# Three-per-block RMS norms: squares of seven norms summed over chunks on GpSimd, one ones-product in place of eight

### What does this kernel compute?

```python
def rms_norm(x, g):
    xf = x.astype(jnp.float32)
    y = xf * lax.rsqrt(jnp.mean(xf * xf, axis=-1, keepdims=True) + NORM_EPS)
    return (y * g.astype(jnp.float32)).astype(x.dtype)
...
        h = h + y @ w_out[l]
        m = rms_norm(h, mlp_norm[l]) @ w_up[l]
        h = h + jnp.square(jax.nn.relu(m)) @ w_down[l]
        gate = jax.nn.sigmoid((rms_norm(h, ple_norm[l]) @ w_ple_gate[l]).astype(jnp.float32)).astype(h.dtype)
        h = h + gate * (p[l] @ w_ple_proj[l])
    return rms_norm(h, final_norm)
```

### What does the change do?

For all three norms of blocks 0 and 1 and norm 0 of block 2 (seven of the twelve), GpSimd squares each chunk in fp32 and adds it to an fp32 sum; the last addition writes the sum of the eight chunks in bf16, and TensorE runs one product with ones. Each addition waits for the square before it. Fp32 tiles for this lie where `sqh` lies. The planned cost of these units falls from 1.72 to 0.22, so that all units of the three windows are spread anew over the same pairs. The other five norms are as before.

```diff
+def added(tb, k):
+    return tb < 2 or (tb == 2 and k == 0)
+
+def squares_until(tb, k):
+    return sum(1 if added(t_, k) else 8 for t_ in range(tb + 1))
...
-    costs_ = [u_[1] if u_[0] == "gap" else COST[u_[0]] for u_ in us_]
+    costs_ = [u_[1] if u_[0] == "gap" else 0.22 if u_[0] == "hssq" and added(*u_[1:]) else COST[u_[0]] for u_ in us_]
...
     hb_ = G.take("hb", 8 * 512, BF16)
+    sq_at = G.at
     sq_h = G.take("sqh", 8 * 512, BF16)
+    sum_h = T(nc, "sumh", 512, F32, sq_at)
+    sq_n = [T(nc, f"sqn{i}", 512, F32, sq_at + 2048 + i * 2048) for i in range(2)]
+    sum_b = T(nc, "sumb", 512, BF16, sq_at + 6144)
...
             def h_sq(tb, d, k):
+                if added(tb, k):
+                    h_ = H[tb % 2].c(d * 512, (d + 1) * 512)
+                    if d == 0:
+                        q.on(square(sum_h.full(), h_))
+                        return
+                    q.on(square(sq_n[d % 2].full(), h_))
+                    e.wait_ge(q.sem, q.n)
+                    if d < 7:
+                        q.on(e.tensor_tensor(out=sum_h.full(), in0=sum_h.full(), in1=sq_n[d % 2].full(), op=ALU.add))
+                    else:
+                        e.tensor_tensor(out=sum_b.full(), in0=sum_h.full(), in1=sq_n[d % 2].full(), op=ALU.add).then_inc(s_hs[k], 1)
+                    return
                 square(SQ_[tb].c(d * 512, (d + 1) * 512), H[tb % 2].c(d * 512, (d + 1) * 512)).then_inc(s_hs[k], 1)
...
             def hssq(tb, k):
                 u = ("hssq", tb, k)
                 bank_free(USE[u])
+                if added(tb, k):
+                    e.wait_ge(s_hs[k], squares_until(tb, k))
+                    mm(FB(u), ones.full(), sum_b.full(), True, True).then_inc(s_fp, 1)
+                    return
                 for d in range(8):
-                    e.wait_ge(s_hs[k], 8 * tb + d + 1)
+                    e.wait_ge(s_hs[k], squares_until(tb, k) - 7 + d)
                     i_ = mm(FB(u), ones.full(), SQ_[tb].c(d * 512, (d + 1) * 512), d == 0, d == 7)
                 i_.then_inc(s_fp, 1)
```

### What did one profiled run look like?

One profiled execution on the slowest core, in us unless ns is written; L12 is line 12 of the kernel. 1 busy time (PEld: TensorE's weight loads), 2 busy tenths in 40 slices (PEclk: granted clock), 3 DMA queues, 4 the chain that ended last, 5 costly groups with the idle time before them and its releaser, 6 DMA issues.

```text
span 1526.7 us, 20752 instructions; the slowest of 8 cores (1519.4 to 1526.7 us)
## 1 busy us (share of the span) xinstructions
PE 1306.9 (86%) x6208; PEld 528.2 (35%) x6208; DVE 651.5 (43%) x870; ACT 979.6 (64%) x1243; POOL 279.0 (18%) x315
## 2 busy tenths in 40 slices
PE   2799788746267778999999899999889999999995
PEld 1355443212012222333333333333333333344442
DVE  1588474688852223323123532312443322264316
ACT  4445644787899998776657777655778776534204
POOL 1455344111002201100111210001220001130014
PEclk9899899877589999999999999999999999999998
DMA  7624238999910060222321142422204232336441
GB/s 186 122 36 63 43 42 97 111 111 111 114 25 1 1 193 21 93 89 83 110 84 55 56 145 104 145 84 85 78 32 146 83 138 84 111 111 200 152 152 56
DMA packets 45160, 143.07 MB, mean 94 GB/s; under 512 B 13440, under 2 KB 22784, under 8 KB 34176
## 3 DMA queue, kind: packets, MB, share of 16 engines
q1 hardware_dynamic: 32480, 110.29, 21.1%
q0 software_dynamic: 12576, 31.46, 17.3%
HBM read 164.81 MB, written 29.36 MB: 127 GB/s over the span
## 4 chain that ended last, share of the span: by engine, by line
PE 65%; ACT 14%; DVE 8%; issue 8%; DMA 3%; POOL 1%; DVEq 0%; ACTq 0%; SPq 0%; POOLq 0%
PE ps L605 65%; ACT PT L905 8%; DMA xT<-xT 2%; ACT lr L905 1%; ACT L912 1%; DVE HF L1364 1%; DVE H L1195 1%; ACT la L905 1%; ACT li L905 1%; DVE li L1189 1%; POOL wbf L517 1%; DVE li L1195 1%; DMA wsq<-w_in 1%; DVE dg L1192 0%; DVE gz L1189 0%
## 5 line engine op out<-in xcount | busy, mean ns | idle before, releaser
L905 ACT ACTIVATE PT<-ps,misc 128x1024 bf16<-128x1024 f32 x512 | 538.0, 1112 | 116.4 <-PE ps L605 116.0
L605 PE MATMUL ps<-PT,VX 128*128 128x512 bf16 x1024 | 272.4, 389 | 7.1 <-DVE y L1399 7.1
L605 PE MATMUL ps<-QT,KT 64*128 64x512 bf16 x1024 | 173.3, 389 | 73.3 <-ACT PT L905 66.7
L605 PE MATMUL ps<-AT,ring 128*128 128x512 bf16 x1024 | 234.7, 382 | 0.0
L605 PE MATMUL ps<-hb,ring 128*128 128x512 bf16 x960 | 223.2, 379 | 1.0 <-DVE gz L1189 1.0
L1189 DVE TENSOR_TENSOR AT<-rl 128x512 bf16<-128x512 f32 x128 | 88.1, 690 | 229.2 <-ACT rl L905 229.2
L1189 DVE TENSOR_TENSOR gz<-ps,rr 128x512 f32<-128x512 f32 x64 | 44.3, 691 | 286.8 <-PE ps L605 284.7
L435 POOL TENSOR_TENSOR sqh<-H 128x512 bf16<-128x512 f32 x72 | 74.8, 1039 | 405.8 <-DVE H L1189 329.9
L605 PEld LDWEIGHTS ps<-AT,ring 128*128 128x128 bf16 x1024 | 100.9, 99 | 123.0 <-issue 3.9
L905 ACT ACTIVATE rl<-ps 128x512 f32<-128x512 f32 x128 | 76.3, 596 | 103.4 <-PE ps L605 98.8
L605 PEld LDWEIGHTS ps<-PT,VX 128*128 128x128 bf16 x1024 | 80.4, 98 | 164.9 <-issue 106.3
(11 more groups left out here) (124 smaller groups left out, 1373.8 us busy)
## 6 DMA issues: line engine op xcount, KB each, us to landing
ring<-wbf SPq DMA_DIRECT2D x80, 1024.0 KB, 4.8
wbf<-wst POOLq DMA_DIRECT2D x20, 1024.0 KB, 102.6
xT<-xT POOLq DMA_DIRECT2D x8, 1024.0 KB, 11.7
H<-xT SPq DMA_DIRECT2D x4, 2048.0 KB, 12.5
out<-H SPq DMA_DIRECT2D x24, 256.0 KB, 7.8
wsq<-w_in SPq DMA_DIRECT2D x8, 384.0 KB, 8.2
wsf<-w_in SPq DMA_DIRECT2D x8, 256.0 KB, 7.9
wsg<-w_in SPq DMA_DIRECT2D x8, 256.0 KB, 8.7
```

Source lines behind the costliest of these rows:

```text
L605: return e.matmul(out, lhsT=lhsT, rhs=rhs, start=start, stop=stop)
L905: return e.activation(out=out, in_=in_, func=func, **kw)
```

### What were the times without the change?

| | |
|---|---|
| time, median of 3 (lowest to highest) | 1529.06 us (1527.83 to 1529.92) |
| profiled execution: its time, its span | 1528.26 us, 1526.7 us |
| spans of the 8 cores | 1519.4 to 1526.7 us |
| TensorE busy over the span | 86% (6208 products) |
| ScalarE, VectorE, GpSimd busy over the span | 64%, 43%, 18% |
| share of TensorE in the chain that ended last | 65% |
| squares `sqh` on GpSimd | 72 of 1.04 us |

### What happened to the run time?

Change in run time: -0.39%.

The changed kernel took 1523.36 us against 1528.8 us, ratio 0.9961 (95% interval 0.9947 to 0.9974): about 6 us faster, where 4.8 us had been forecast. A second comparison gave 1523.6 against 1528.3 us, ratio 0.9967 (0.9956 to 0.9979).

The account below looks back on a forecast made before the run. TensorE was taken to bound the attention loop; -7.5 us (five norms), +2 us (norm 2, twice) and +0.7 us (shifted slots) gave -4.8 us, or 1524.3 us, with a range of 1519.5 to 1529.5.

Parts of the forecast that it names:

- TensorE bounds the loop: Attention loop: TensorE busy 247.18 of 260 us, 0.219 us a product, so seven products fewer save 1.5 us a norm.
- Norms 0 and 1 have room for the added latency: Five norms: sum at norm 1 there at about 810.0, just in time, norm 0 with more room; together -7.5 us.
- Norm 2 loses 1 us in each of two blocks: At block ends the single product waits until about 849.2: 1 us lost instead of 1.5 won, twice, +2 us.
- The additions find room on GpSimd: 49 additions at about 1.04 us each, like a square, go to GpSimd, which works 25.26 of 260 us.
- The new spread costs 0.7 us: Attention loop: slots shift so that ScalarE's exponentials are waited for, an allowance of +0.7 us.
- The strongest way to the other side: Rival: GpSimd's additions late in several norms, new spread costs more bank and exponential waits, 1532.5 us; slower 0.12.

### Why was the prediction near in its total and wrong in its parts?

**The main cause.** The measured gain is that of the new schedule: the lower planned cost of the norm units moved 82 of the 250 units spread over the attention pairs by one pair, and TensorE waits less for ScalarE's exponentials (15.3 us instead of 20.7 on core 0, over pairs 64 to 256 of the attention loop, called the loop here). With only that done and all eight products kept, the kernel took 1523.4 us against 1528.3 before, ratio 0.9967 (0.9954 to 0.998), as much as the whole change (0.9961 and 0.9967 in two comparisons). The saved products came on top, and the two norms at the ends of blocks took as much away. In steps, by medians of one comparison on one chip:

| kernel | time, us | step, us | step in the prediction |
|---|---|---|---|
| before | 1528.3 | | |
| new spread alone | 1523.4 | -4.9 | +0.7 |
| and one product in norms 0 and 1 (five norms) | 1519.0 | -4.4 | -7.5 |
| and one product in norm 2 of blocks 0 and 1 (the change) | 1523.6 | +4.6 | +2 |
| together | | -4.7 | -4.8 |

The total was right by luck: an error of 5.6 us in the spread and errors of 3.1 and 2.6 us in the norms cancelled. The ratios have intervals of about 2 us to either side, and so have the steps. They are also steps in one order. The sums on GpSimd with every unit in its old slot gave ratio 0.9982 (0.9971 to 0.9992), 2.8 us, where the same sums on top of the new spread gave nothing. Whether the two parts really hinder each other is not shown, as that difference is within the intervals of the ratios: TensorE's wait for the sum of norm 2 was 5.36 us with the new spread and 3.37 us with the old, but its whole time not busy in the loop grew by 5.6 us or more with the new and by 5.2 to 5.9 us with the old.

**TensorE bounds the loop: right.** With one product in the five norms that have room, TensorE's busy time on core 0 of the loop fell by 10.2 us (708.4 to 698.2 us) and its loop by 9.1 us (739.6 to 730.5). Part of that is the clock: TensorE's granted clock falls now and then for a moment, each time by the same amount, 1.7 us of full clock, and core 0 had two such drops in the one kernel and none in the other. On core 6, with two drops in both kernels, busy time fell by 6.8 us and the loop by 5.7 us, from 739.6 to 733.9. The 35 products were priced at 0.219 us, 7.7 us in all. That price is 260 us of span over 1185 products, idle time included, where the busy time is 0.209 us a product. It came out right for these products even so: eight took 1.89 us and one 0.38, so seven take 1.51 us. The time moved by only 4.4 us where 7.5 had been forecast, which is the most mis-sized term after the spread. It follows the slowest core, and there the loop went from 739.6 to 735.2 us, on cores with three drops where all cores had two.

**Norms 0 and 1 have room for the added latency: right.** At norm 1 TensorE waited 0.23 us for the sum. The forecast was that it would come just in time. At norm 0 it did not wait for it.

**Norm 2 loses 1 us in each of two blocks: right in sign, too small.** Against its eight products in the same slots, the single product cost 4.6 us in two blocks, 2.3 us in each. Three things were mis-sized or left out. (1) The addition was priced like the square, 1.04 us; the records show 1.27 us in 45 of 49 places and 1.52 us in the last two additions of each of the two blocks. (2) The last chunk was taken to come alone, as it did before; the new spread puts the updates of chunks 6 and 7 into one pair, and GpSimd then has a square, an addition, a square and an addition in a row, 842.19 to 847.56 us. TensorE's wait was 5.36 us, not 2.7; with the old spread it was 3.37 us. A part came back behind it, as the forecast allowed: TensorE's waits of 1.2 us for the squares of the attention norm went, and those for the scaled attention output (`yan`) fell from 3.6 to 1.7 us on core 0. (3) The clock was left out. TensorE stood from about 842.3 to 847.7, and the granted clock went from 1.00 to 0.50, that is from 2.4 to 1.2 GHz, and four products with V took 1.89 us instead of 1.04. Over all cores the loop of the changed kernel had four to seven drops where it had two to four before. The Trainium skill, "TensorE: Matmul & The Clock Gate", in the section "HAM oscillation — how this bites in real kernels", describes this for waits on DMA: TensorE is throttled in the wait and starts the next products cold. The trace agrees, with GpSimd as the one waited for: 0.62 and 0.50 in the 4 us of the wait from 844 us on, and 0.50 in the 2 us behind it.

**The additions find room on GpSimd: right on average, wrong at the end of a block.** GpSimd's busy time from 570 to 830 us was 47.90 us of 260, which says nothing of the moment when its result is the next thing needed. With the additions left out, and with them the sum over seven of the eight chunks, the kernel took 1515.5 us, 8.1 us less than the change, though VectorE's busy time differed by only 2.5 us; TensorE's wait at the end of block 0 was 2.76 us instead of 5.36. And when the norm-2 units were moved two pairs later, the kernel took 1521.2 us against 1531.4 before in that comparison (ratio 0.9934, 0.992 to 0.9949), but TensorE then waited 3.84 us for the squares of the attention norm, which stood behind the additions in GpSimd's queue. The wait belongs to GpSimd's order of work, not to the place of the product.

**The new spread costs 0.7 us: wrong in sign.** It was a small allowance for added waits, and none was counted. The windows are filled by a rounding rule, and with the lower total a third of the units in them fell into a neighbouring pair. In a pair with little or no other work TensorE soon has nothing left but attention and waits for ScalarE's exponentials. On core 0 these waits fell from 20.7 us in 35 places to 15.3 us in 23: 1.7 us behind two pairs that had been empty, 3.7 us behind six that had had one or two units. Against that stand 2.5 us of new waits for the last square of norm 2 and 0.7 us for the bf16 copy. That makes TensorE's time not busy 2.0 us shorter (33.2 to 31.2 us). The other 1.4 us of the 3.4 us that core 0's loop lost are in busy time, with the same products and two drops in both. A likely part of it is that a wait also lengthens the busy time: four score products in one go are 0.61 us on record, but 0.39 us twice when a wait parts them. With 0.17 us for each of the eight waits fewer of all kinds that is an estimated 1.4 us. On the slowest core the drops also went from four to two, and its loop from 746.3 to 739.6 us.

**The strongest way to the other side** was that the additions come late in several norms and the spread costs more waits. The first happened in two norms of seven, and the second was reversed.

**What stays open.** Why the clock drops away from the ends of blocks moved as they did is not shown: each kernel has one profiled execution, the places differ from core to core within it, and whether the spread's gain on the slowest core would stay with another small shift of the units was not tried. Nor does the loop hold all of the time: the slowest core's span less its loop lay between 780.4 us (before) and 784.5 us (norm 2 moved later, on another chip), and why was not looked for. That the drop at the end of a block follows from the wait rests on kernels with the same slots there: eight products and a wait of 1.25 us, no drop on any core; a wait of 2.76 us, one drop on six of eight; a wait of 5.36 us, two on all. The first also runs seven products ahead of its wait, and that was not separated from the length of the wait. The length does not settle it alone: with every unit in its old slot, waits of 3.1 to 3.9 us went with one drop, and with norm 2 moved later, one of 3.8 us with two.

### What carries over to other kernels?

When an edit touches a cost that a static schedule is computed from, run the new schedule alone with the old work: here it was worth as much as the whole change, and the rest of the edit gave nothing measurable on top of it. A pair of steps with one short unit can leave the busiest engine waiting as much as an empty one, so count those too. When work moves from a full engine to one with room, look at the last of its operations before each hand-over, queue them one by one with their own durations, and see what else stands behind them in that engine's order. A sum on the helper engine pays where its last operand comes early (five norms here), not where the product is next (two norms), and on a kernel of many cores price the clock drop that follows a long wait, on the slowest core.

### What did the runs show of the hardware that was not expected?

- GpSimd's `tensor_tensor` on 128x512 fp32 took 1.04 us when both inputs were the same tile (the squares of `H`, fp32 or bf16 out) and 1.26 us at least when they were two tiles (the additions), up to 1.52 us. It is not the operation: GpSimd's products of two different tiles of that size, early in the kernel (`t<-qn,GSq`, last line), took 1.27 us as well.

```profile
L452 POOL TENSOR_TENSOR sqn<-H x49: 1032/1039/1042, 602.4 to 1142.9; 128x512 f32<-128x512 f32 x49
L575 POOL TENSOR_TENSOR sumh<-sumh,sqn x42: 1262/1267/1524, 603.6 to 1141.7; 128x512 f32<-128x512 f32 x42
L577 POOL TENSOR_TENSOR sumb<-sumh,sqn x7: 1262/1269/1524, 621.5 to 1144.1; 128x512 bf16<-128x512 f32 x7
...
L490 POOL TENSOR_TENSOR t<-qn,GSq x16: 1255/1266/1279, 44.1 to 160.4; 128x512 f32<-128x512 f32 x16
```

  The Trainium skill, "GPSIMD Engine Reference", section 3.1, gives about 2.6 cycles an element for `tensor_tensor` at 1.2 GHz, by which 512 elements are an estimated 1.11 us before the cost of starting; the squares are a little under that, and the additions over it. What makes an addition 1.27 or 1.52 us was not tried; the four of 1.52 us are the last two of each block, one of 1.27 us just before them ran beside a busy VectorE too.
- The drops of the granted clock are alike, 1.7 us of clock each, and lie at different places on different cores of one execution of the same program: the loop of the kernel before was 743.0 us on six cores with two drops and 746.3 us on the two cores with four. The fastest kernel here by its loops, with sums in five norms, had from none to three, and 730.5 to 735.2 us. A change of 5 us in the slowest core's time can so be three drops; only the busy time and the waits of single cores tell it from a change of work.
